# Differential attention, retention and a gated output stage on eight cores: bank-wise products, earlier reads and gate loads, and an output tail on VectorE alone

## The edit

In the attention stage the eight products of a step go bank by bank, and at the start of a group each bank waits only for its own last read. The gated read of a z unit (`zz`) comes ahead of the closing reads of a group when its turn falls on an even step. The share of units given to the last step of an odd group is 1.8 in place of 1.4. In the output stage the third load of gate weights (turn 2) is issued once the first two sets left TensorE, ahead of the scaling of `w_out`; the scaling starts two sets later, and further gate loads are issued right behind a set's sum. The row loads and first residual loads of SP come later. The last two channel blocks over tokens 1024 to 1535 are done in halves of 256 tokens, with tiles 8 and 9 between, so two tiles are left after the last set. ScalarE and GpSimd leave the normalization: VectorE does (Z - mean) * gain and then times root plus shift, in two passes; the last tile's second pass and store go in two halves.

```diff
--- before.py
+++ after.py
@@ -642,7 +640,7 @@
         closes = GROUP_STEPS[pos] > 1 and kp == GROUP_STEPS[pos] - 2
         return 2.2 if last else 0.6 if closes else 1.0
     if last:
-        return 1.4
+        return 1.8
     return 0.0 if kp == 0 else 1.0
 
 
@@ -692,7 +690,8 @@
         for g in range(6):
             gi = h * 6 + g
             for kp in range(GROUP_STEPS[g]):
-                post = []
+                post = [ev for at_, ev in later if at_ <= gs and ev[0] == "zz" and gs % 2 == 0]
+                later = [(at_, ev) for at_, ev in later if ev not in post]
                 last = kp == GROUP_STEPS[g] - 1
                 done += unit_share(g, kp, gs)
                 if last:
@@ -844,14 +843,14 @@
             pe.wait_ge(s.u_dve, U2[h, "v", (kp + 1) // 2] + 1)
         if h == 0 and pos == 0 and kp == 0:
             pe.wait_ge(s.cv_ld, 32)
-        if kp == 0 and gi:
-            pe.wait_ge(s.o_rd, 5 * gi)
         pe.wait_ge(s.ex, gs + 1)
         E = t.E[gs % 3]
         last = kp == GROUP_STEPS[pos] - 1
-        for j in range(2):
-            _, vap = keys2(t, h, pos, kp, j)
-            for qt in range(2):
+        for qt in range(2):
+            if kp == 0 and gi:
+                pe.wait_ge(s.o_rd, 5 * gi - 1 + qt)
+            for j in range(2):
+                _, vap = keys2(t, h, pos, kp, j)
                 for m in range(2):
                     ins = pe.matmul(PS[:, 4 + qt, m * 256:m * 256 + 129],
                                     lhsT=E[:, m, j, qt * 128:(qt + 1) * 128], rhs=vap,
@@ -1473,18 +1472,20 @@
 
 
 
-OUT_SETS = [(j, tg) for j in range(8) for tg in (0, 1)] + [(j, 2) for j in range(8)]
+OUT_SETS = ([(j, lo, 512) for j in range(8) for lo in (0, 512)] + [(j, 1024, 512) for j in range(6)]
+            + [(j, lo, 256) for lo in (1024, 1280) for j in (6, 7)])
+NSETS = len(OUT_SETS)
 NB4 = 6
 
 
 def wg_turn(n):
 
-    return n // 2 if n < 16 else n - 8
+    return n // 2 if n < 16 else n - 8 if n < 24 else n - 10
 
 
 def set_end(turn):
 
-    return 2 * turn + 1 if turn < 8 else turn + 8
+    return 2 * turn + 1 if turn < 8 else turn + 8 if turn < 14 else turn + 10
 
 
 def wg_buffer(turn):
@@ -1517,7 +1518,7 @@
 
     pe = nc.tensor
     n, q = u // 4, u % 4
-    j, tg = OUT_SETS[n]
+    j, lo, w = OUT_SETS[n]
     b = wg_buffer(wg_turn(n))
     pe.wait_ge((s.wg_ld0, s.wg_ld1, s.wg_ld2)[b], 16 * wg_count(wg_turn(n)))
     if u >= NB4:
@@ -1526,10 +1527,10 @@
     else:
         wait_read3(pe, s, PLAN3.in_bank[u])
     if q == 3 and n in (0, 1, 16):
-        pe.wait_ge(s.b_dve, PLAN3.dve_at["ot", 7, tg])
+        pe.wait_ge(s.b_dve, PLAN3.dve_at["ot", 7, lo // 512])
     src = t.hTa if q < 2 else t.oagT if q == 2 else t.orgT
     for kt in range(8):
-        ins = pe.matmul(t.PS[:, u % NB4, :], lhsT=t.WG[b][:, kt, q * 128:(q + 1) * 128], rhs=src[:, kt, tg * 512:(tg + 1) * 512],
+        ins = pe.matmul(t.PS[:, u % NB4, 0:w], lhsT=t.WG[b][:, kt, q * 128:(q + 1) * 128], rhs=src[:, kt, lo:lo + w],
                         start=(kt == 0), stop=(kt == 7))
     ins.then_inc(s.g_pe, 1)
 
@@ -1537,27 +1538,28 @@
 def out_tanh(nc, t, s, n, q):
 
     act = nc.scalar
-    j = OUT_SETS[n][0]
+    j, lo, w = OUT_SETS[n]
     if n >= 2 and q == 0:
         act.wait_ge(s.g_m, n - 1)
     act.wait_ge(s.g_pe, g_at(4 * n + q))
-    act.activation(out=(t.ta, t.tr)[q][n % 2], in_=t.PS[:, (4 * n + q) % NB4, :], func=AF.Tanh, scale=0.5,
+    act.activation(out=(t.ta, t.tr)[q][n % 2][:, 0:w], in_=t.PS[:, (4 * n + q) % NB4, 0:w], func=AF.Tanh, scale=0.5,
                    bias=t.bgTh[:, 8 * q + j:8 * q + j + 1]).then_inc((s.g_a, s.g_r)[q], 1)
 
 
 def out_product(nc, t, s, n, q):
 
     dve = nc.vector
-    g = (t.ta, t.tr)[q][n % 2]
+    w = OUT_SETS[n][2]
+    g = (t.ta, t.tr)[q][n % 2][:, 0:w]
     dve.wait_ge((s.g_a, s.g_r)[q], n + 1)
     dve.wait_ge(s.g_pe, g_at(4 * n + 2 + q))
-    dve.scalar_tensor_tensor(out=g, in0=g, scalar=1.0, in1=t.PS[:, (4 * n + 2 + q) % NB4, :],
+    dve.scalar_tensor_tensor(out=g, in0=g, scalar=1.0, in1=t.PS[:, (4 * n + 2 + q) % NB4, 0:w],
                              op0=ALU.add, op1=ALU.mult).then_inc((s.g_ta, s.g_tr)[q], 1)
 
 
 def tile_bank(tt):
 
-    return 2 * (tt - 9) if tt >= 9 else 6
+    return {10: 2, 11: 4}.get(tt, 6)
 
 
 def pe_out(nc, d, t, s):
@@ -1568,41 +1570,29 @@
         W = t.WOc if tt < 4 else t.WOl
         if tt == 0:
             pe.wait_ge(s.wo, 16)
-        if tt in (0, 4, 8):
-            pe.wait_ge(s.g_m, 24 if tt == 8 else 16)
+        if tt in (0, 8, 10):
+            pe.wait_ge(s.g_m, {0: 16, 8: 24, 10: 26}[tt])
         for hf in range(2):
-            if 0 < tt < 9:
+            if 0 < tt < 10:
                 pe.wait_ge(s.z_add, 2 * tt + hf - 1)
             for kt in range(8):
                 ins = pe.matmul(PS[:, tile_bank(tt) + hf, :], lhsT=t.mT[:, kt, tt * 128:(tt + 1) * 128],
                                 rhs=W[:, kt, hf * 512:(hf + 1) * 512], start=(kt == 0), stop=(kt == 7))
             ins.then_inc(s.o_pe, 1)
 
-    for n in range(2, 24):
+    for n in range(2, NSETS):
         for q in range(4):
             out_unit(nc, t, s, 4 * n + q)
         if n >= 16:
             tile(n - 16)
-    for tt in range(8, 12):
+    for tt in range(10, 12):
         tile(tt)
 
 
 def act_out(nc, d, t, s):
-    act = nc.scalar
-    PS = t.PS
-
-    def norm(tt):
-        u = tt % 4
-        act.wait_ge(s.z_nb, tt + 1)
-        act.activation(out=t.Z[u], in_=t.Z[u], func=AF.Identity, scale=t.rsb[u], bias=t.nbb[u]).then_inc(s.y_n, 1)
-
-    for n in range(2, 24):
+    for n in range(2, NSETS):
         out_tanh(nc, t, s, n, 0)
         out_tanh(nc, t, s, n, 1)
-        if n >= 17:
-            norm(n - 17)
-    for tt in range(7, 12):
-        norm(tt)
 
 
 def dve_out(nc, d, t, s):
@@ -1621,30 +1611,38 @@
             dve.wait_ge(s.o_pe, 2 * tt + hf + 1)
             dve.scalar_tensor_tensor(out=t.Z[u][:, cols], in0=t.X4[tt % 3][:, cols], scalar=ALPHA, in1=PS[:, tile_bank(tt) + hf, :],
                                      op0=ALU.mult, op1=ALU.add).then_inc(s.z_add, 1)
-        for hf in range(2):
             dve.wait_ge(s.z_add, 2 * tt + hf + 1)
-            dve.bn_stats(out=t.st6b[u][:, hf, :], in_=t.Z[u][:, hf * 512:(hf + 1) * 512]).then_inc(s.z_st, 1)
+            dve.bn_stats(out=t.st6b[u][:, hf, :], in_=t.Z[u][:, cols]).then_inc(s.z_st, 1)
         dve.wait_ge(s.z_st, 3 * tt + 2)
         dve.bn_aggr(out=t.mvb[u], in_=t.st6b[u]).then_inc(s.z_st, 1)
 
-    def shift(tt):
-        dve.wait_ge(s.y_g, tt + 1)
-        dve.tensor_tensor(out=t.Z[tt % 4], in0=t.Z[tt % 4], in1=t.lnrow[:, 1, :], op=ALU.add).then_inc(s.y_b, 1)
-
-    for n in range(2, 24):
+    def finish(tt, parts):
+        u = tt % 4
+        dve.wait_ge(s.z_st, 3 * tt + 3)
+        if tt == 0:
+            dve.wait_ge(s.ln_ld, 16)
+        dve.scalar_tensor_tensor(out=t.Z[u], in0=t.Z[u], scalar=t.mvb[u][:, 0:1], in1=t.lnrow[:, 0, :],
+                                 op0=ALU.subtract, op1=ALU.mult).then_inc(s.y_c, 1)
+        dve.wait_ge(s.y_c, tt + 1)
+        dve.wait_ge(s.z_var, 2 * tt + 2)
+        w = D // parts
+        for hf in range(parts):
+            cols = slice(hf * w, (hf + 1) * w)
+            dve.scalar_tensor_tensor(out=t.Z[u][:, cols], in0=t.Z[u][:, cols], scalar=t.rsb[u], in1=t.lnrow[:, 1, cols],
+                                     op0=ALU.mult, op1=ALU.add).then_inc(s.y_b, 1)
+
+    for n in range(2, NSETS):
         out_product(nc, t, s, n, 0)
         out_product(nc, t, s, n, 1)
+        if n >= 17:
+            finish(n - 17, 1)
         if n >= 16:
             mix(n - 16)
-            if n >= 18:
-                shift(n - 18)
-    for tt in range(8, 12):
-        mix(tt)
-        shift(tt - 2)
-    shift(10)
-    dve.wait_ge(s.y_n, 12)
-    dve.tensor_tensor(out=t.Z[3], in0=t.Z[3], in1=t.lnrow[:, 0, :], op=ALU.mult).then_inc(s.y_g, 1)
-    shift(11)
+    mix(10)
+    finish(9, 1)
+    mix(11)
+    finish(10, 1)
+    finish(11, 2)
 
 
 def pool_out(nc, d, t, s):
@@ -1660,41 +1658,30 @@
         u = tt % 4
         pool.wait_ge(s.z_st, 3 * tt + 3)
         pool.tensor_tensor(out=t.rsb[u], in0=t.mvb[u][:, 1:2], in1=t.eps2[:, 0:1], op=ALU.add).then_inc(s.z_var, 1)
-        pool.wait_ge(s.z_var, 3 * tt + 1)
+        pool.wait_ge(s.z_var, 2 * tt + 1)
         pool.tensor_tensor(out=t.rsb[u], in0=t.rsb[u], in1=t.mhalf2[:, 0:1], op=ALU.pow).then_inc(s.z_var, 1)
-        pool.wait_ge(s.z_var, 3 * tt + 2)
-        pool.tensor_tensor(out=t.nbb[u], in0=t.mvb[u][:, 0:1], in1=t.rsb[u], op=ALU.mult).then_inc(s.z_var, 1)
-        pool.wait_ge(s.z_var, 3 * tt + 3)
-        pool.tensor_tensor(out=t.nbb[u], in0=t.zero1, in1=t.nbb[u], op=ALU.subtract).then_inc(s.z_nb, 1)
-
-    def gain(tt):
-        pool.wait_ge(s.y_n, tt + 1)
-        pool.tensor_tensor(out=t.Z[tt % 4], in0=t.Z[tt % 4], in1=t.lnrow[:, 0, :], op=ALU.mult).then_inc(s.y_g, 1)
-
+
+    pool.wait_ge(s.g_pe, 8)
+    load_wg(nc, d, t, s, 2)
     pool.wait_ge(s.b_dve, PLAN3.dve_at["ot", 7, 2])
```

(48 more changed lines are left out.)

## The program it belongs to

```python
h = layernorm(x) * (1 + scale) + shift
qa, ka, va, za, qr, kr, vr, zr = split(h @ w_in)
p = softmax(q @ k.T * scale)                      # two maps per head, 8 heads
oa = (p[0] - lam * p[1]) @ v
oa = oa * rsqrt(mean(oa ** 2) + LN_EPS) * subln_g * (1 - lam_init)
oa = (oa * silu(za)) @ w_pa
orr = layernorm(retention_forward + retention_backward) * ret_gn_g
orr = (orr * silu(zr)) @ w_pr
ga, gr = split(sigmoid(h @ w_gate + b_gate))
m = ga * oa + gr * orr
out = m @ w_out
y = layernorm(ALPHA * x + gate * out) * ln_g + ln_b
```

## The kernel as it stood

| profile before | value |
|---|---|
| spans of the eight cores | 1105.3 to 1112.6 us |
| mean granted TensorE clock of the cores | 0.952 to 0.976 of full speed |
| PE busy | 955.5 us (86%) |
| ACT busy | 564.3 us (51%) |
| DVE busy | 559.9 us (50%) |
| POOL busy | 387.6 us (35%) |
| chain that ended last, by engine | PE 66%, DVE 10%, issue 9%, DMA 7%, ACT 4%, POOL 3% |
| one load of WG, issue to landing (median of 16) | 10.8 us |
| one store of y, issue to landing (median of 12) | 2.7 us |
| VectorE, 128x512 residual or gated product | 0.69 us |
| VectorE, 128x512 statistics | 0.68 us |
| VectorE, statistics merged (128x12) | 0.21 us |
| matmul 128x512, 16 in a row (one tile) | 3.45 us |

### Its profile

How to read it: one execution, slowest core, us unless ns; L and a number is a source line. 1 busy time by engine, 2 the same in 40 slices (tenths; PEclk the granted TensorE clock), 3 DMA queues, 4 the chain that set the end, 5 groups by cost and what they waited for, 6 DMA issues and landing times.

```text
span 1112.6 us, 26541 instructions; the slowest of 8 cores (1105.3 to 1112.6 us)
## 1 busy us (share of the span) xinstructions
PE 955.5 (86%) x9296; PEld 636.2 (57%) x9296; DVE 559.9 (50%) x1481; ACT 564.3 (51%) x838; POOL 387.6 (35%) x552
## 2 busy tenths in 40 slices
PE   1267898999989899998999799999999859999992
PEld 1255565566656656565665487777777424444441
DVE  1265456464564646456554445555555401114676
ACT  1277684756656565665657346666666311111222
POOL 2235233142342315143332202222232387223556
PEclk9578899999999999999999899999999979999997
DMA  9994030020203002020414002222263175858953
GB/s 176 221 279 115 5 59 2 20 40 11 49 2 58 3 20 40 11 48 3 70 28 77 2 12 31 33 34 35 31 89 103 44 159 89 113 77 148 176 147 151
DMA packets 58032, 78.24 MB, mean 70 GB/s; under 512 B 5552, under 2 KB 48304, under 8 KB 57648
## 3 DMA queue, kind: packets, MB, share of 16 engines
q0 software_dynamic: 42640, 38.80, 25.2%
q1 hardware_dynamic: 13392, 37.30, 9.9%
q10 hardware_dynamic: 1872, 0.44, 0.3%
HBM read 103.80 MB, written 11.53 MB: 104 GB/s over the span
## 4 chain that ended last, share of the span: by engine, by line
PE 66%; DVE 10%; issue 9%; DMA 7%; ACT 4%; POOL 3%; DVEq 0%; SPq 0%; ACTq 0%; POOLq 0%
PE PS L1532 14%; PE PS L856 12%; PE PS L790 10%; PE PS L1237 10%; PE PS L835 6%; PE PS L787 4%; DMA s_wm<-w_mod 3%; PE PS L1577 3%; DMA s_XT<-xs 3%; PE PS L1242 3%; DVE s_oa L1050 2%; DVE s_on L1079 2%; DMA s_WG<-wg 1%; ACT s_onr L1349 1%; DVE s_o L1046 1%
## 5 line engine op out<-in xcount | busy, mean ns | idle before, releaser
L909 ACT ACTIVATE s_E<-PS 128x1024 bf16<-128x1024 f32 x304 | 299.0, 1021 | 179.6 <-PE PS L835 169.1
L856 PE MATMUL PS<-s_vS,s_E 128*128 128x129 bf16 x2176 | 170.0, 221 | 14.5 <-DVE s_oa L1050 9.1
L856 PEld LDWEIGHTS PS<-s_vS,s_E 128*128 128x128 bf16 x2176 | 133.5, 98 | 67.5 <-issue 47.4
L790 PE MATMUL PS<-s_hTa,s_WA 128*128 128x512 bf16 x576 | 153.9, 379 | 11.1 <-DVE s_tza L1012 11.1
L1532 PE MATMUL PS<-s_hTa,s_WG 128*128 128x512 bf16 x384 | 91.1, 392 | 12.7 <-DMA s_WG<-wg 11.3
L1132 POOL TENSOR_TENSOR s_ss<-s_ss,s_eps 128x2 f32<-128x2 f32 x48 | 10.2, 212 | 234.6 <-DVE s_o L1054 234.6
L1237 PE MATMUL PS<-s_WR,s_hTa 128*128 128x256 bf16 x768 | 89.9, 273 | 0.0
L835 PE MATMUL PS<-s_qT,s_kT 64*128 64x256 bf16 x1088 | 86.9, 273 | 2.9 <-ACT s_E L909 2.8
L1102 POOL TENSOR_TENSOR s_rs<-s_rs,s_ropeS 128x512 f32<-128x512 f32 x48 | 60.8, 1266 | 80.3 <-DVE s_rs L1020 80.3
L1237 PEld LDWEIGHTS PS<-s_WR,s_hTa 128*128 128x128 bf16 x768 | 73.8, 98 | 7.9
L790 PEld LDWEIGHTS PS<-s_hTa,s_WA 128*128 128x128 bf16 x576 | 50.0, 98 | 42.5 <-issue 14.3
(11 more groups left out here) (186 smaller groups left out, 1771.0 us busy)
## 6 DMA issues: line engine op xcount, KB each, us to landing
s_WG<-wg POOLq DMA_DIRECT2D x16, 1024.0 KB, 10.8
s_XT<-xs SPq DMA_DIRECT2D x20, 512.0 KB, 14.3
s_WA<-wa POOLq DMA_DIRECT2D x8, 1024.0 KB, 10.8
s_WR<-wr POOLq DMA_DIRECT2D x8, 768.0 KB, 9.4
s_X<-xs SPq DMA_DIRECT2D x12, 512.0 KB, 6.3
y<-s_Z SPq DMA_DIRECT2D x12, 512.0 KB, 2.7
s_wm<-w_mod POOLq DMA_DIRECT2D x5, 1024.0 KB, 27.6
s_Z<-w_out SPq DMA_DIRECT2D x8, 512.0 KB, 6.5
```

The lines of the kernel that those rows point to most:

```text
L790: ins = pe.matmul(PS[:, b, :], lhsT=W[:, x, c0:c0 + 128], rhs=hcols(t, x, a * 512, 512), start=(x == 0), stop=(x == 7))
L856: ins = pe.matmul(PS[:, 4 + qt, m * 256:m * 256 + 129], lhsT=E[:, m, j, qt * 128:(qt + 1) * 128], rhs=vap, start=(kp == 0 and j == 0 and m ...
L909: act.activation(out=t.E[gs % 3], in_=PS[:, b:b + 2, :].rearrange("p m (j q) -> p m j q", j=2), func=AF.Exp, scale=0.125).then_inc(s.ex, 1)
```

## A guess before measuring

TensorE was taken to bound all stages touched, so only its waits and the tail could be won: 13 + 9 + 8 - 1 = 29 us, less 3 us, giving 1086 us, range 1078 to 1097.

## On the chip

Run time went down by 2.4%.

The changed kernel takes 1085.94 us (median), against 1112.39 us; the ratio of the runs is 0.9761, with a 95% interval of 0.9742 to 0.978. That is 26.5 us or 2.4% faster. The slowest core has a span of 1084.6 us (the eight: 1079.0 to 1084.6), the mean granted TensorE clock of the cores is 0.966 to 0.986.

What follows compares the result with a forecast made beforehand.

Steps and rivals of the forecast that it cites:

- Attention, z read: Attention stage: reading z ahead of the group's reads removes most of TensorE's 11.1 us wait in 7 places; counted 8 us.
- what comes back as wait for the product banks: Attention stage: part of the 11.1 us returns because the product banks are read at the same moment; 8 us remain counted.
- Attention, product order and share: Attention stage: bank by bank, groups may start one read (about 0.3 us) sooner; with larger odd-last-step share, 5 us.
- Start of the output stage: Output stage: third gate load issued at about 886.5 instead of 896.9 lands near 900; 10 us less, counted 9 us.
- later, tighter loads: Output stage, start: 1 us of the 10 us gain left to gate loads that come later and tighter.
- Tail: Behind TensorE's last matmul: VectorE's remaining work falls from 16.8 to 9 us, 7.8 us less, plus 0.3 on the halved store.
- Halved sets: Last output sets: matmuls of 256 columns cost about 1 us more in all.
- Clock: Whole kernel: 3 us taken off, as denser TensorE may get less clock than 0.953 and other cores wait elsewhere.
- The strongest way to the other side: Clock 4% lower over attention costs 20 us, VectorE holds up TensorE in half sets by 10 or more: 1116 us; slower 0.02.

## Review

### Why the prediction was right in its total, and where its terms were off

The forecast was 1086 us with a range of 1078 to 1097, 26 us less than before; measured were 1085.94 us, 26.5 us less. The main cause, as forecast, is that TensorE, which bounds the kernel, lost three idle stretches: 10.8 us at the start of the output stage, 10.3 us in the attention stage, and 6.7 us behind its last matmul (means of the eight cores, out of 27.6 us). With the third load of gate weights and the scaling of w_out back in their old places the first came back in full (11.2 us), and with the last sets whole 5.5 us of the gain at the end were lost. Putting back the attention parts cost 1.0 us (VectorE's gated read), 3.8 us (the order of the products) and -1.0 us (the share of projection matmuls on odd last steps), and for read and share together 5.0 us. That the total came out within a microsecond is luck: the terms were off by up to 2.7 us, both ways.

**Attention, z read: cause half right, size too large.** The prediction named the order of reads on VectorE as what removes TensorE's 11.1 us of wait for the gated read of a z unit, and counted 8 us. The early read is one of two sufficient remedies; the other is the larger share of projection matmuls on a group's odd last step (1.8 in place of 1.4), by which the next user of that bank starts two steps later. With the read late again but the larger share kept, the wait stayed away and the stage grew by 1.0 us; with the share at 1.4 and the early read kept it stayed away too and the stage was 1.0 us shorter (504.2 against 505.2 us). Only with both put back did 11.1 us in 7 places return, and then the stage grew by 5.0 us. The prediction had deducted 3 us for what comes back as wait for the product banks. With the share at 1.4 the late read cost 6.0 us of stage time (510.2 against 504.2), so the early read gives back 5 us of the 11.1, and mostly elsewhere than forecast: 4.0 us as a wait for the normalized tile that TensorE transposes (6.6 us in 8 places against 2.6 in 1, on one core), 0.7 us at the product banks.

**Attention, product order and share: 5 us forecast for both.** With the old order of the products put back the stage took 509.0 in place of 505.2 us, 3.8 us more, and the waits for the product banks grew from 15.6 us in 23 places to 23.8 us in 38. Alone the order is worth 5.3 us: the kernel with both the late read and the share of 1.4 has in this stage nothing else of the change, and took 510.2 us against 515.5 before. The prediction did not name the 5.8 us that TensorE waited for exponentials at the products. They are gone with the new order alone, and gone as well with the old order beside the early read and the larger share, so either sufficed here too. The share was counted in with the gain; beside the early read it is a loss of 1.0 us, and only beside the late read a gain of some 3.7 us (506.5 against 510.2). The two terms together were put at 13 us and measured at 10.3 us.

Part of that miss stays open. Within the stage TensorE's waits went from 44.3 to 30.3 us (means of the eight cores), 14.0 us less, but its busy time rose from 469.2 to 473.0 us for the same number of recorded matmuls. No run shows why.

**Start of the output stage: 9 us forecast, 10.8 us measured.** The step was right: the third load of gate weights was held back by two scalings of w_out and two sums on GpSimd, not by its buffer, and issued 0.5 us behind the second set it arrives in time. Mis-sized was the price of the stall. The 9 us came from the longest of the eight waits, 11.3 us; before the change TensorE stood 7.4 to 11.3 us for this load, 9.1 on average. The forecast left out the clock behind the stall: the granted clock was 0.50 of full speed (1.2 GHz) in the 3.5 us behind the wait and 0.84 from 915 to 918 us, and the first 16 matmuls took 5.18 to 6.38 us on the eight cores in place of 3.61, 2.3 us more on average. So the stall cost 9.1 + 2.3 us, of which 0.9 us (mean) came back as shorter waits at the next load and what followed them. The stretches of the kernel before, on the core with the 11.3 us wait (columns: TensorE, its weight loads, VectorE, ScalarE, GpSimd, the granted clock, the DMA share, GB/s):

```profile
905.00:911.00 6.00, 0.02 (x1) 0.05 (x2) 0.00 (x0) 0.00 (x0) 5.98 (x5) 0.50 0.69 157
911.00:914.50 3.50, 3.50 (x9) 1.26 (x10) 0.00 (x0) 0.00 (x0) 3.50 (x2) 0.50 0.96 300
915.00:918.00 3.00, 3.00 (x13) 1.23 (x12) 0.00 (x0) 1.03 (x2) 0.10 (x1) 0.84 1.01 178
```

The page "TensorE: Matmul & The Clock Gate" of the Trainium skill, in its part on the clock gate, says that TensorE's clock is halved when it has been idle and returns only once it has worked again; the trace agrees, with 0.50 in the wait and behind it.

The 1 us set aside for later, tighter loads was right: on four of the eight cores the next load came 0.6 to 2.1 us late.

**Tail: 8.1 us forecast, 6.7 us measured.** VectorE's work behind the last matmul was put at 9 us and took 10.5 us. The rest of tile 9 took 2.0 us in place of 0.8, since VectorE lagged by more; tile 11's residual and statistics took 3.2 us as forecast; the finishes of tiles 10 and 11 took 2.7 and 2.9 us in place of 2.5 each: the two dependent passes have a gap of 0.2 us between them, and the last pass in two halves took 1.41 us in place of 1.28. Most of the gain comes from the order of the work: with the last sets whole and four tiles left behind them, but VectorE alone finishing, the tail was 16.8 us (12.8 with the change, 19.5 before), where VectorE needs 5.7 us for each tile and TensorE 3.45.

**Halved sets: 1 us forecast, 0.1 us measured.** A set of 256 columns takes 3.50 us, half of a whole one's 6.91 and 0.05 more.

**Clock: 3 us taken off, no lower clock found.** In the attention stage the granted clock was 0.99 to 1.00 on all eight cores, before and after, and over the whole span it was 0.952 to 0.976 before and 0.966 to 0.986 after. Without the deduction the sum was 29 us, against 27.6 us by the means of the cores: 2.7 us too much for the attention stage and 1.4 us for the tail, 1.8 us too little for the gate load, and 0.9 us of cost too much for the halves. The deduction covered these errors by accident. The strongest way to the other side, a clock 4% lower and a TensorE held up by VectorE in the half sets, did not come: the stretch of the last sets and tiles took 90.1 us against 90.0.

### What to carry to other kernels

When one wait can be removed by reading a buffer earlier or by starting its next user later, test both together and each alone: here either sufficed, and doing both cost 1 us more than the early read alone. A wait in a chain of short waits is worth only what the next one leaves, here 6.0 of 11.1 us; a long stall for data is worth more than its length, here 1.3 to 2.9 us more behind waits of 7 to 11 us, since TensorE's clock is low behind it. At the end of a kernel compare the per-tile time of the engine that finishes with that of the engine that feeds it: where the former is longer (5.7 against 3.45 us), move tiles ahead of the last feeding work before shortening the chain.

### What the runs showed of the hardware

- The price of a short stall is not told by its length. In the changed kernel the cores that waited 0.56, 1.20 and 1.34 us for gate weights then ran 16 matmuls in 3.61 us; the core that waited 2.13 us ran them in 5.30 us. The granted clock was 1.00 behind the wait of 1.34 us (903.3 to 907 us) and 0.59 behind that of 2.13 us (904 to 907 us). Over all traces of this case, each of the 26 waits for gate weights of up to 1.43 us (between 880 and 1000 us) was followed by 3.61 us. Of ten waits of 2.1 to 3.3 us eight were followed by 4.92 to 6.44 us, but two by 3.61: with the old product order two cores both waited 2.33 us, and one then needed 5.30 us, the other 3.61. And a wait of 1.34 us in front of the first gate matmuls, behind the sparser retention work, gave 5.30 us on all eight cores of the changed kernel, but 3.61 us on three cores of the kernel with the old product order. The 2.13 us wait and the slow matmuls behind it cost 3.8 us and made that core the slowest one (its sets took 125.4 us, against 121.4 to 122.9 on the others). Rows of core 6 and core 2 of the changed kernel, and of core 3 of the kernel with the old product order:

```profile
903.36 3.61 PE L1533 MATMUL PS<-s_hTa,s_WG 128*128 128x512 bf16 x15 [1.34 <-DMA s_WG<-wg]
```

```profile
904.19 5.30 PE L1533 MATMUL PS<-s_hTa,s_WG 128*128 128x512 bf16 x16 [2.13 <-DMA s_WG<-wg]
```

```profile
907.71 3.61 PE L1533 MATMUL PS<-s_hTa,s_WG 128*128 128x512 bf16 x16 [2.33 <-DMA s_WG<-wg]
```

- VectorE's pass over a tile with two SBUF inputs grows when GpSimd works. Before the change the shift took 1.23 us alone but 2.97 us where GpSimd's gain (2.35 us) had started 0.46 us earlier:

```profile
1060.37 2.35 POOL L1672 TENSOR_TENSOR s_Z<-s_Z,s_lnrow 128x1024 f32<-128x1024 f32 x1 [1.48 <-ACT s_Z L1597]
...
1060.83 2.97 DVE L1632 TENSOR_TENSOR s_Z<-s_Z,s_lnrow 128x1024 f32<-128x1024 f32 x1
```

The page "SBUF — State Buffer" of the Trainium skill, in its section on who interferes with whom, says that the two engines share a port pair that one of them holds for a whole instruction. The row agrees: GpSimd's remaining 1.89 us and the pass's own 1.23 us make 3.12 us, near the 2.97. After the change no tile pass is left on GpSimd, and the second pass takes 1.28 us alone and 2.02 us where GpSimd's sum of a whole set runs. It goes the other way too: that sum, 1.26 us alone, takes 2.17 us where VectorE's first pass (1.28 us) started 0.23 us before it.
